# Top-k extraction finished inside attention, page search between block sums, a third weight unit loaded earlier

### Which function is being tuned?

```python
def _att_sample(q, k, v, iq, iw, ik, cache_k, cache_v, cache_idx_k, page_table, layer):
    ...
    idx, valid = _indexer_topk(iq, iw, ik_all, q_pos, min(TOPK_MAX, (past + T) // 4))
    in_past = idx < past
    pidx = jnp.minimum(idx, past - 1)
    phys = jax.vmap(lambda pt, pg: pt[pg])(page_table, pidx // PAGE_SIZE)
    off = pidx % PAGE_SIZE
    ...
def reference(...):
    for i in range(DEPTH):
        ...   # layer 0: attention, prompt and sample; layer 1: projections, convolution, delta rule
```

### What was edited?

All 46 remaining extraction instructions run in `prompt_attend`. In `dn_inputs` the merge moves to the second pair of blocks, and the page search is split into its comparisons and its additions, which stand between the sums of pairs two and three. Two input sums move from the end of `dn_inputs` to the start of `conv_attend`. The buffers of the fourth weight slot, the third unit of weights of `dn_sample` and the state `S_s` now share one place, so that this third unit is loaded at the end of `conv_attend`, not at the start of `dn_sample`.

```diff
-NX_P, NX_B = 50, 88
+NX_P, NX_B = 50, 96
...
-            rounds(0, 1)
...
-            rounds(1, 2)
             for p in range(1, PAIRS):
                 part1(p)
                 if p + 1 < PAIRS:
...
-                if p < 3:
-                    rounds(3 * p - 1, 3 * p)
+                elif p == 2:
+                    merged()
                 else:
-                    merged()
+                    compared(keep, sel, dve, link, 1)
                 part2(p)
                 out12(p)
-                if p < 3:
-                    rounds(3 * p, 3 * p + 1)
+                if p == 2:
+                    compared(keep, sel, dve, link, 0)
+                elif p == 3:
+                    added(keep, sel, dve, link, 1)
                 out21(p)
                 if p + 1 < PAIRS:
                     sums_b(p + 1)
-                    rounds(3 * p + 1, 3 * p + 2)
-            page_rows(keep, sel, dve, link, 0)
-            page_rows(keep, sel, dve, link, 1)
+                if p == 2:
+                    added(keep, sel, dve, link, 0)
...
-            x11, x12, x22 = xT[:, half1, 0:512], xT[:, half1, 512:1024], xT[:, half2, 512:1024]
-            t1, t2 = keep["w_out_s"][:, half1, :], keep["w_out_s"][:, half2, :]
-            link(dve.tensor_tensor(t1, x12, x11, ALU.subtract))
-            link(dve.tensor_tensor(t2, x22, t1, ALU.subtract))
...
+def compared(keep, sel, dve, link, u):
 
     found = keep["scores"][:, 0:NPG // 4 * TOPK].rearrange("p (g k) -> p g k", k=TOPK)
-    phys2 = sel["phys2"].rearrange("p (u k) -> p u k", u=2)
     for g in range(NPG // 4):
         n = u * NPG // 4 + g
         ins = dve.tensor_scalar(found[:, g, :], sel["pg2"], float(n), sel["ptf"][:, n:n + 1], ALU.is_equal, ALU.mult)
     link(ins)
+
+
+def added(keep, sel, dve, link, u):
+
+    found = keep["scores"][:, 0:NPG // 4 * TOPK].rearrange("p (g k) -> p g k", k=TOPK)
+    phys2 = sel["phys2"].rearrange("p (u k) -> p u k", u=2)
     for g in (8, 4, 2):
         link(dve.tensor_tensor(found[:, 0:g, :], found[:, 0:g, :], found[:, g:2 * g, :], ALU.add))
     link(dve.tensor_tensor(phys2[:, u, :], found[:, 0, :], found[:, 1, :], ALU.add))
...
 (conv_attend)
             for a in range(2):
                 sp.dma_start(ws[:, a, :, :], d["dn_w_in"].rearrange("l (k p) n -> p (l k) n", p=P)[:, :, a * 512:(a + 1) * 512]).then_inc(ws_in[a], 16)
+            sp.wait_ge(prod, made(PAIRS - 1, 6))
+            sp.dma_start(keep["w_more_s"], wv[:, :, 1024:1536]).then_inc(env["stores"]["ws_in2"], 16)
             store(NCH - 2)
             store(NCH - 1)
...
             row_numbers()
+            link(dve.tensor_tensor(t1x, t3x, xT[:, half1, 0:512], ALU.subtract))
+            link(dve.tensor_tensor(t2x, b22, t1x, ALU.subtract))
             dve.tensor_tensor(t4[:], t2x, b21, ALU.subtract).then_inc(t_ok, 1)
...
 (dn_sample)
             sp.dma_start(cb_n[:], d["state_dn_conv"].rearrange("b l i n -> (b l i) n")).then_inc(cb_in, 16)
-            load(2)
```

More of the change, by code:

```diff
@@ L1527, in dn_inputs @@
         x = [ahead[:, 0, :], ahead[:, 1, :], sb("x_dn", [P, DM])[:]]
-        junk = sb("junk_dn", [P, DM])
         gx = ahead[:, 2, :]
@@ L1538, in dn_inputs @@
         ba, al, dtb, w_ch, cw_n = (keep[k] for k in ("ba", "a_log", "dt_bias", "w_ch", "conv_w_nat"))
+        junk = w_ch[:, WR, :, :].rearrange("p k n -> p (k n)")
         once = sem("dn_once")
@@ L1868, in out21 @@
                 dve.tensor_tensor(th[:, 1, 0:512], u2, bank(p, 0), ALU.subtract).then_inc(c21_ok, 1)
-            def rounds(a, e):
-                between(dve, NX_B + a, NX_B + e)
             norm(2)
@@ L1907, in _ @@
             link(dve.scalar_tensor_tensor(phys, phys, float(PAGE), sel["of"], ALU.mult, ALU.add))
-            x11, x12, x22 = xT[:, half1, 0:512], xT[:, half1, 512:1024], xT[:, half2, 512:1024]
-            t1, t2 = keep["w_out_s"][:, half1, :], keep["w_out_s"][:, half2, :]
-            link(dve.tensor_tensor(t1, x12, x11, ALU.subtract))
-            link(dve.tensor_tensor(t2, x22, t1, ALU.subtract))
-def page_rows(keep, sel, dve, link, u):
+def compared(keep, sel, dve, link, u):
     found = keep["scores"][:, 0:NPG // 4 * TOPK].rearrange("p (g k) -> p g k", k=TOPK)
-    phys2 = sel["phys2"].rearrange("p (u k) -> p u k", u=2)
     for g in range(NPG // 4):
@@ L1987, in conv_attend @@
         y = sb("y_ch", [P, YR, SEQ])
-        w3 = sb("w_ch3", [P, KT, P])
         sums = sb("weight_sums", [P, 4, 4, P])
@@ L2038, in weights @@
         def weights(c):
-            return w3[:] if c % 4 == 3 else w[:, c % 4, :, :]
+            return w[:, c % 4, :, :]
         half1, half2 = slice(0, 4), slice(4, 8)
@@ L2671, in dn_sample @@
         w_ba = sb("w_ba_s", [P, KT, 16])
-        w_more = sb("w_more_s", [P, KT, 512])
         home = keep["home"][:].rearrange("p (a k n) -> p a k n", a=2, k=KT)
-        w = [home[:, 0], home[:, 1], w_more[:]]
+        w = [home[:, 0], home[:, 1], keep["w_more_s"]]
         x, th = keep["y_t0"], keep["gz_t0"]
@@ L2702, in dn_sample @@
         wz_in, cb_in, wb_in = sem("wz_in"), sem("cb_in"), sem("wb_in")
-        w_in = [env["stores"]["ws_in0"], env["stores"]["ws_in1"], sem("ws_in2")]
+        w_in = [env["stores"]["ws_in0"], env["stores"]["ws_in1"], env["stores"]["ws_in2"]]
         rsh = sb("rs_half_s", [P, 1])
@@ L4022, in build @@
         stores = {k: ctx.enter_context(nc.semaphore(k)) for k in (
-            "st0", "st1", "ik_out0", "ik_out1", "iwl_out", "pa_once", "wz_in0", "dx_in0", "dx_in1", "dss_ok", "drs_ok", "dxn_ok", "wo_s_in0", "wo_s_in1", "xs_in", "dg_in", "ws_in0", "ws_in1", "ys_done", "front_in", "q1_in", "gy1_in", "ss_in", "nbs_out", "extract", "y1_out0", "y1_out1", "z_out0", "z_out1",
+            "st0", "st1", "ik_out0", "ik_out1", "iwl_out", "pa_once", "wz_in0", "dx_in0", "dx_in1", "dss_ok", "drs_ok", "dxn_ok", "wo_s_in0", "wo_s_in1", "xs_in", "dg_in", "ws_in0", "ws_in1", "ws_in2", "ys_done", "front_in", "q1_in", "gy1_in", "ss_in", "nbs_out", "extract", "y1_out0", "y1_out1", "z_out0", "z_out1",
             "qkv_out0", "qkv_out1", "qkv_out2", "qkv_out3", "qkv_out4", "qkv_out5", "nb_out", "y2_out0", "y2_out1", "s_out")}
@@ L4065, in build @@
         sampled = ctx.enter_context(ExitStack())
-        for name, shape in (("w_out_s", [P, H, 512]), ("home", [P, H * DM]), ("y_t0", [P, DM]), ("conv_w", [P, 4 * CONV // P]), ("dn_gain", [P, KT])):
+        for name, shape in (("w_out_s", [P, H, 512]), ("home", [P, H * DM]), ("y_t0", [P, DM]), ("conv_w", [P, 4 * CONV // P]), ("dn_gain", [P, KT]), ("S_s", [P, DB // 2 * H, HD])):
             keep[name] = sampled.enter_context(nc.sbuf_tensor(name, shape, F32))
         keep["sel"] = selection_homes(keep["home"])
+        ring = keep["S_s"][:].rearrange("p a b -> p (a b)")
+        keep["w_ch"] = ring.rearrange("p (c k n) -> p c k n", c=WR + 1, k=KT)
+        keep["w_more_s"] = ring.rearrange("p (k n) -> p k n", k=KT)
         ch_psum = ctx.enter_context(ExitStack())
@@ L4071, in build @@
         with ExitStack() as both:
-            for name, shape in (("ba", [P, NB, 16]), ("a_log", [P, H]), ("dt_bias", [P, H]), ("w_ch", [P, WR, KT, P]), ("conv_w_nat", [CW_TAPS * CONV // P, P])):
+            for name, shape in (("ba", [P, NB, 16]), ("a_log", [P, H]), ("dt_bias", [P, H]), ("conv_w_nat", [CW_TAPS * CONV // P, P])):
                 keep[name] = sb(name, shape, F32, both)
@@ L4081, in build @@
         for name, shape in (("qkv_t0", [P, 3 * H, P]), ("gz_t0", [P, DM]), ("qkv_t1", [P, 3 * H, P]), ("gz_t1", [P, DM]), ("y_t1", [P, DM]),
-                            ("S_s", [P, DB // 2 * H, HD]), ("tri", [P, 2, P]), ("blk", [P, 2, P]), ("m1c", [P, 2, P]),
+                            ("tri", [P, 2, P]), ("blk", [P, 2, P]), ("m1c", [P, 2, P]),
                             ("m2c", [P, 2, P]), ("lev", [P, 7, P]), ("bsel", [P, DB]), ("i16", [H * NB, 256]), ("b16", [P, 32])):
```

### Where does the old version spend its time?

How to read it: one execution, slowest core, us unless ns; L and a number is a source line. 1 busy time by engine, 2 the same in 40 slices (tenths; PEclk the granted TensorE clock), 3 DMA queues, 4 the chain that set the end, 5 groups by cost and what they waited for, 6 DMA issues and landing times. The chain is left out here.

```text
span 1862.5 us, 26707 instructions
## 1 busy us (share of the span) xinstructions
PE 1725.1 (93%) x10053; PEld 994.1 (53%) x10053; DVE 1272.8 (68%) x2068; ACT 760.2 (41%) x1805; POOL 520.7 (28%) x588
## 2 busy tenths in 40 slices
PE   6888999999997999998997999999986978999997
PEld 5553434444445566665443544444433976777774
DVE  1389977899995698993678456463634686776772
ACT  2337878761214334332211242222112554655540
POOL 2121301000011111001223777777703412223220
PEclk8999999999998999999998999999998989999999
DMA  4123640010015211202313555555677454333320
GB/s 136 37 93 131 227 144 14 29 57 29 29 71 214 93 45 57 102 12 105 92 45 90 150 169 164 169 162 170 203 259 272 116 183 127 100 96 81 78 67 34
DMA packets 159447, 207.37 MB, mean 111 GB/s; under 512 B 45160, under 2 KB 109120, under 8 KB 159296
## 3 DMA queue, kind: packets, MB, share of 16 engines
q1 hardware_dynamic: 117336, 149.65, 24.4%
q0 software_dynamic: 16896, 50.35, 8.8%
q10 hardware_dynamic: 25088, 5.66, 1.5%
HBM read 161.89 MB, written 43.74 MB: 110 GB/s over the span
## 5 line engine op out<-in xcount | busy, mean ns | idle before, releaser
L930 PE MATMUL acc<-w_qg,xnT 128*128 128x512 f32 x384 | 169.1, 593 | 0.0
L1147 DVE MAX8 top_v<-scores 128x8 f32<-128x4100 f32 x32 | 141.7, 4427 | 0.3
L1149 DVE FIND_INDEX8 top_i<-top_v,scores 128x8 uint32<-128x4100 f32 x32 | 141.5, 4423 | 0.0
L1151 DVE MATCH_REPLACE8 scores<-top_v,scores 128x4100 f32<-128x4100 f32 x32 | 141.2, 4414 | 0.0
L2129 POOL DMA_INDIRECT home<-in_cache_v,rowidx x128 | 129.8, 1014 | 39.0 <-issue 38.7
L3451 PE MATMUL PY<-home,ogT_dn 128*128 128x512 f32 x288 | 133.5, 609 | 5.7 <-DVE y_t L3937 5.1
L930 PEld LDWEIGHTS acc<-w_qg,xnT 128*128 128x128 f32 x384 | 71.1, 190 | 81.6 <-issue 81.6
L1348 PE MATMUL ring<-w_out_att,ogT_blk 128*128 128x512 f32 x256 | 111.4, 593 | 2.8 <-DMA w_out_att<-in_att_w_out 1.7
L930 PE MATMUL acc<-w_kvq,xnT 128*128 128x512 f32 x256 | 111.4, 593 | 0.0
L2452 DVE SCALAR_TENSOR_TENSOR y_ch<-x_pad,conv_w,y_ch 128x1024 f32<-128x1024 f32 x72 | 92.5, 1285 | 2.6
L1381 ACT COPY pT_blk<-tp_blk 128x512 f32<-128x512 f32 (+3 forms) x96 | 43.1, 486 | 124.1 <-PE tp_blk L1318 123.9
(11 more groups left out here) (535 smaller groups left out, 3589.3 us busy)
## 6 DMA issues: line engine op xcount, KB each, us to landing
w_ch<-in_dn_w_in SPq DMA_DIRECT2D x24, 512.0 KB, 5.4
qkv_d<-y_ch SPq DMA_DIRECT2D x24, 512.0 KB, 3.2
qkv_t<-qkv_d SPq DMA_DIRECT2D x8, 1536.0 KB, 8.0
home<-in_dn_w_in SPq DMA_DIRECT2D x5, 2048.0 KB, 13.1
x<-in_x_all SPq DMA_DIRECT2D x9, 512.0 KB, 4.1
out_y_all<-y_t SPq DMA_DIRECT2D x9, 512.0 KB, 2.9
w_kvq<-in_att_w_in SPq DMA_DIRECT2D x2, 2048.0 KB, 11.0
w_qg<-in_att_w_in SPq DMA_DIRECT2D x2, 2048.0 KB, 17.0
```

The costliest lines, as they stand in the source:

```text
L930: ins = pe.matmul(acc[rows(n), k % ACC, :], xnT[:, kk, cols(n)], w[:, kk, :], start=(kk == 0), stop=(kk == KT - 1))
L1147: link(dve.max(v, scores[:]))
L1149: dve.max_index(top_i[:, 8 * r:8 * r + 8], v, scores[:])
L1151: link(dve.match_replace(scores[:], v, scores[:], -3e38))
```

### What were the times without the change?

| What | Value |
|---|---|
| Time, median of 3 runs | 1854.57 us (1853.92 to 1863.4) |
| Profiled execution, its own time | 1864.39 us |
| Its span | 1862.5 us |
| TensorE (PE) busy | 1725.1 us, 93% |
| VectorE (DVE) busy | 1272.8 us, 68% |
| ScalarE (ACT), GpSimd (POOL) busy | 760.2 us, 520.7 us |
| DMA | 207.37 MB, mean 111 GB/s |

### What was predicted before the run?

The prediction took attention as bound by TensorE with VectorE almost full, and the inputs' stage as ending late because of VectorE; 1854.6 + 15 - 9.4 - 1 - 4 + 1 = 1856 us, range 1844 to 1867.

### Faster or slower?

The kernel now needs 0.99% more time.

The changed kernel takes 1880.51 us (median of 10 runs, 1872.49 to 1886.39). The kernel before, in 10 runs, takes 1860.86 us, a little more than the three runs that stand above. The ratio as estimated is 1.0099, with a 95% interval of 1.0074 to 1.0124.

What follows compares the result with a forecast made beforehand.

Steps and rivals of the forecast that it cites:

- Attention grows by about 15 us: In attention: the eight extraction instructions moved there exceed VectorE's idle time and lengthen the stage by about 15 us.
- 31 us into 13.1 us of idle time, so 18 us too many: Attention, 645 to 839 us: about seven moved instructions, 31 us, meet 13.1 us of idle VectorE, 18 us too many.
- ring and tail: In attention: the two-slot ring and the tail of the last block hide perhaps 3 us of VectorE's excess work.
- The inputs' stage gains 9.4 us and about 1 from the clock: End of inputs' stage: TensorE's 10.04 us wait nearly goes, gaining about 9.4 us, perhaps 1 more from matmuls not slowed.
- The third unit of weights gains 4 us in the sample step and costs 1 at the convolution's end: Sample stage: asking for this unit earlier gains about 4 us; stores behind the early load cost 1 us at convolution's end.
- two megabytes fewer there should give about 4 us: Sample stage, which waits for transfers (4.8 us before z products, 3.6 us for two units): less loading gains about 4 us.

### Why was the prediction wrong?

**The main cause.** Eight extraction instructions of about 4.5 us each, put into attention, lengthened it from 300.4 to 326.6 us, by 26.2 us where 15 were forecast; the rest of the change gains less than that. With all of the change kept but those eight cut to 64 of 4,100 columns, the kernel took 1856.67 us, 0.9962 of the kernel before, so that the rest gains about 7 us; with only the eight moved and nothing else changed it took 1887.38 us, 1.0127 of the kernel before; with the whole change, 1880.51 us, 1.0099.

**Attention grows by about 15 us: the direction was right, the size was not.** The step that failed was "31 us into 13.1 us of idle time, so 18 us too many", of which ring and tail should hide 3 more. It took VectorE's idle time in attention for one stock that fills before anything is paid. Seven of the instructions fell into blocks 3 to 7 (a block reaches from one residual addition to the next), which had 17.0 us of idle VectorE. Its work there rose by 31.0 us; by the prediction's rule the blocks should have grown by 14.0 us, less what ring and tail hide. They grew by 24.6 us, and 10.6 us of idle time were left: only 6.4 us were hidden, where the prediction hid 16.

Idle time can be filled, but block by block, and where an instruction stands in the gap. In the last of the five blocks the changed kernel's VectorE was idle 0.2 us, and the block grew by about what did not fit: 8.82 us of added work less 2.26 us of idle time is 6.56 us, and it grew by 6.8. With 42 instructions in attention in place of 46, the two blocks that got the three extra ones were filled to 0.2 us too and grew by 3.2 and 2.2 us, where 3.0 and 2.0 us did not fit; three blocks with as many long instructions as before, at partly other places, grew by 4.0 us together. Of the 10.4 us that stay idle in the changed kernel's other four blocks, 7.2 us are waits right behind the residual addition: VectorE needs the next logits, which TensorE can't form before that addition has freed a slot of their two-slot buffer, the ring. Here is that place in the same block, first in the kernel before, then with 42 instructions, where one of them happens to stand directly behind the addition:

```profile
699.28 1.22 DVE L1454 TENSOR_TENSOR w_kvq<-w_kvq,ring 128x1024 f32<-128x1024 f32 x1
...
702.21 1.02 DVE L1429 CUSTOM_DVE_ANT_0 lm<-ring,key_mask,q_scale 128x768 f32<-128x768 f32 x1 [1.63 <-PE ring L1309]
```

```profile
707.29 1.22 DVE L1455 TENSOR_TENSOR w_kvq<-w_kvq,ring 128x1024 f32<-128x1024 f32 x1
...
708.56 4.42 DVE L1150 FIND_INDEX8 top_i<-top_v,scores 128x8 uint32<-128x4100 f32 x1
712.90 1.00 DVE L1430 CUSTOM_DVE_ANT_0 lm<-ring,key_mask,q_scale 128x768 f32<-128x768 f32 x1
```

The wait of 1.63 us is gone. In every traced block 3 to 7 with an instruction at that place there is no such wait, and in every one without it is 1.2 to 2.6 us. The change's spread has none there in blocks 3 to 5. This is read from the traces; a spread built on it was not tried.

**What the prediction left out: the clock.** The prediction said that the instructions would take VectorE's time in attention; that TensorE's own work there gets slower by it, it put at nothing. The waits for the residual addition rose from 4.5 to 14.7 us, up to 4.7 us at once, and behind the long ones TensorE ran slower. In the changed kernel's timeline the logits of a head before and after such a wait are these:

```profile
752.88 1.46 PE L1309 MATMUL ring<-kT,w_kvq 128*128 128x512 f32 x4
754.17 0.82 PE L1318 MATMUL tp_blk<-ident,lm 128*128 128x128 f32 x6
754.83 1.50 PE L1331 MATMUL o_blk<-v_nat,pT_blk 128*128 128x128 f32 x12
760.07 3.32 PE L1309 MATMUL ring<-kT,w_kvq 128*128 128x512 f32 x4 [3.74 <-DVE w_kvq L1454]
763.19 1.49 PE L1318 MATMUL tp_blk<-ident,lm 128*128 128x128 f32 x6
```

and busy time with the granted clock (PEclk, third figure from the end) in stretches before, just after and later is:

```profile
752.80:754.30 1.50, 1.50 (x9) 0.92 (x8) 1.47 (x3) 0.66 (x3) 0.69 (x1) 1.00 0.00 0
760.10:763.30 3.20, 3.20 (x5) 1.45 (x6) 3.20 (x1) 0.00 (x0) 1.04 (x1) 0.50 0.41 164
764.50:768.00 3.50, 3.50 (x19) 2.71 (x19) 1.09 (x2) 1.93 (x5) 0.00 (x0) 0.86 0.91 303
```

A granted clock of 0.50 is the lower of TensorE's two levels, 1.2 GHz: four matmuls that took 1.46 us took 3.32. VectorE in turn is idle for 2.42 us before the logits that follow these, in a block where an instruction does stand behind the residual addition. Seen from TensorE, the growth over blocks 3 to 7 has two parts of like size: waits for VectorE 12.2 us more (17.6 against 5.4), and at a mean granted clock of 0.96 about 9 us lost over 235.3 us (0.04 of it), an estimate; together 21 to 22 of the 24.6 us. The Trainium skill says in "TensorE: Matmul & The Clock Gate", Part 1, that "the default state is throttled, and activity releases the throttle". The trace agrees: 0.50 behind the wait of 3.74 us, 0.86 on average from 764.5 us on.

**It is not the row of four as such.** The change's spread puts four of the instructions in a row beside the output product (attention's output times its weights) that ends each of these blocks. With the same 46 instructions and at most three beside an output product, the wait for the residual addition fell to 4.9 us, the waits for the masked logits rose from 2.9 to 14.1 us, the clock was 0.98, and attention took 323.6 us. That is no clear gain over the change's 326.6 us, since the eight moved alone, in the change's own spread, also gave 323.6 us. A fourth instruction there does cost something, as the waits of 2.5 to 4.7 us for the residual show, but taking it away moved the loss elsewhere: neither of the two spreads makes room for 46.

**The inputs' stage gains 9.4 us and about 1 from the clock: right.** The stage went from 138.6 to 127.9 us, 10.7 less; the wait behind it from 10.04 to 0.32 us, and the sixteen matmuls behind that wait from 8.72 to 7.13 us. One part of the reason was mis-stated: taking the eight out is not enough. With them gone and the page search still at the end the wait was 10.05 us. It is the page search between the block sums, together with the two input sums behind the border, that ends it (the two were not tried apart); the eight had to leave so that the merge, which needs all of them, can come earlier.

**The third unit of weights gains 4 us in the sample step and costs 1 at the convolution's end: the cost was right, the gain was not.** The step of the prediction that failed was "two megabytes fewer there should give about 4 us". The sample step went from 54.7 to 53.4 us; TensorE's wait at its border, which the convolution's row contains, rose from 3.3 to 4.6 us, which undoes it. Wait and step together took 58.0 us before and 58.1 after; with the last eight extraction instructions cut short the border wait was 6.5 us, the step 51.4, and the sum again 57.9. So whatever the step gains, the border takes. Its waits for the two later units fell from 3.6 us to 0.3, yet the z products still waited 5.2 us. By the queue's timeline the z weights were asked for 20.2 us after the step's first matmul, 17.8 before: each later unit needs a slot that a product must first have read, and the first products ran longer behind the border (9.87 us against 8.71). By this reading the step lacks an early request for the z weights, and two megabytes less do not help; it was not tried by itself, and why wait and step add up to the same time stays open.

**The sum.** 26.2 less 10.7, 1.3 and 0.1 is 14.1 us in the stages that the change touches; the prediction had 1.6. Of the difference of 12.5 us, 11.2 are attention's. The forecast also started from 1854.6 us, 6.3 us under the kernel before's median of ten runs.

### What carries over to other kernels?

Idle time of a second engine that works in step with the bottleneck is not one stock. Count it block by block, look at what each gap waits for, and put the added instruction into the gap; what did not fit into its own block was paid in full, in the blocks that were filled here. Where the second engine is as full as this one (93% busy from 645 to 839 us), add to that what the bottleneck loses when its waits get longer and its clock falls: these blocks grew by 24.6 us where added work less idle time was 14.0. And before work is moved to make a stage end earlier, see which part of it stands last: here moving eight instructions out left the wait at the stage's end as it was, and only with the reordering did it go.

### What did the runs show of the hardware?

A single wait of TensorE of 3.74 us was followed by 3.2 us at a granted clock of 0.50, so that the wait cost at least half as much again: 3.32 us for four matmuls in place of 1.46. Waits of up to 1.4 us in the kernel before left the blocks' clock at 1.00.
